# Two transformer blocks in fp32 on one core: small tiles moved so that the stationary operands start at multiples of 512 bytes

**Profile.** The page is one execution under the profiler, slowest core; times in us unless marked ns, Lnnn a source line. Parts: engine busy times, 40 slices in busy tenths (PEclk is TensorE's granted clock), DMA queues, the critical chain, the costliest instruction groups (busy, mean ns, idle before and its releaser), DMA issues.

```text
span 2622.8 us, 32127 instructions
## 1 busy us (share of the span) xinstructions
PE 2551.3 (97%) x12009; PEld 2110.6 (80%) x12009; DVE 2035.5 (78%) x2101; ACT 1295.5 (49%) x1456; POOL 0.2 (0%) x4
## 2 busy tenths in 40 slices
PE   5899999899999999999999999999999999999999
PEld 4788778788888888878988888887888888888887
DVE  6868788888888888887446666565688888888886
ACT  5344564444444445545445445444755555455554
POOL 0000000000000000000000000000000000000000
PEclk8999999999999999999999999999999999999999
DMA  9989879977776655654854444555455665556654
GB/s 343 358 280 327 326 272 346 239 274 256 257 259 215 198 192 193 199 194 142 252 165 145 145 145 157 177 193 176 160 177 194 200 198 192 192 195 200 197 193 144
DMA packets 268685, 568.22 MB, mean 217 GB/s; under 512 B 10401, under 2 KB 47135, under 8 KB 259248
## 3 DMA queue, kind: packets, MB, share of 16 engines
q1 hardware_dynamic: 266530, 563.83, 63.8%
q10 hardware_dynamic: 2064, 3.15, 1.0%
HBM read 561.69 MB, written 5.24 MB: 216 GB/s over the span
## 4 chain that ended last, share of the span: by engine, by line
PE 82%; DVE 5%; ACT 2%; issue 2%; DMA 0%; DVEq 0%; ACTq 0%
PE bank L1502 16%; PE bank L1504 15%; PE bank L1503 15%; PE bank L1910 9%; PE bank L1912 9%; PE bank L1911 9%; DVE wl L2321 2%; DVE TB L2321 1%; ACT wh L726 1%; PE bank L2141 1%; PE bank L1878 1%; PE bank L1457 1%; ACT wh L1137 1%; PE bank L2089 1%; PE bank L2124 0%
## 5 line engine op out<-in xcount | busy, mean ns | idle before, releaser
L2321 DVE TENSOR_TENSOR wl<-raw,wh 128x2048 fp32r<-128x2048 f32 (+4 forms) x506 | 982.9, 1948 | 393.0 <-ACT wh L726 374.4
L726 ACT ACTIVATE wh<-raw 128x2048 fp32r<-128x2048 f32 (+4 forms) x362 | 679.7, 1878 | 948.1 <-PE bank L1504 657.9
L1502 PE MATMUL bank<-wh,XTh 128*128 128x512 f32 (+4 forms) x1368 | 530.7, 388 | 10.1 <-DVE wl L2321 8.7
L1504 PE MATMUL bank<-wh,XTl 128*128 128x512 f32 (+4 forms) x1368 | 520.6, 381 | 0.0
L1503 PE MATMUL bank<-wl,XTh 128*128 128x512 f32 (+4 forms) x1368 | 519.5, 380 | 0.0
L1910 PE MATMUL bank<-wh,XTh 128*128 128x512 f32 x920 | 363.0, 395 | 1.8 <-DVE wl L2321 0.4
L1912 PE MATMUL bank<-wh,XTl 128*128 128x512 f32 x920 | 358.6, 390 | 0.0
L1911 PE MATMUL bank<-wl,XTh 128*128 128x512 f32 x920 | 358.3, 389 | 0.0
L1502 PEld LDWEIGHTS bank<-wh,XTh 128*128 128x128 f32 x1368 | 258.5, 189 | 60.0 <-DVE wl L2321 10.4
L1504 PEld LDWEIGHTS bank<-wh,XTl 128*128 128x128 f32 x1368 | 258.2, 189 | 43.3
L1503 PEld LDWEIGHTS bank<-wl,XTh 128*128 128x128 f32 x1368 | 258.8, 189 | 40.6 <-issue 0.5
(11 more groups left out here) (366 smaller groups left out, 2909.2 us busy)
## 6 DMA issues: line engine op xcount, KB each, us to landing
raw<-in_w_ada SPq DMA_DIRECT2D x64, 1024.0 KB, 5.6
raw<-in_w_in SPq DMA_DIRECT2D x48, 1024.0 KB, 5.2
raw<-in_w_ffn_gate SPq DMA_DIRECT2D x44, 1024.0 KB, 5.1
raw<-in_w_ffn_up SPq DMA_DIRECT2D x44, 1024.0 KB, 5.2
raw<-in_w_ffn_down SPq DMA_DIRECT2D x44, 1024.0 KB, 5.0
raw<-in_w_gate SPq DMA_DIRECT2D x44, 1024.0 KB, 5.1
raw<-in_w_up SPq DMA_DIRECT2D x44, 1024.0 KB, 5.1
raw<-in_w_down SPq DMA_DIRECT2D x44, 1024.0 KB, 5.1
```

What stands on the lines that cost most here:

```text
L726: act.activation(wh[:, st.lin % 2, 0:width], raw[:, st.raw % 4, 0:width], ACT.Copy).then_inc(hi_made, 1)
L1502: pe.matmul(out_, hi_t[:, k, rows], w[0][:, q, :], start=first and q == 0, stop=False)
L1504: mm = pe.matmul(out_, lo_t[:, k, rows], w[0][:, q, :], start=False, stop=last and q == n - 1)
L2321: return dve.tensor_tensor(out_, a, b, op)
```

**Starting point.**

- time, median of 3 runs: 2627.55 us
- span of the profiled execution: 2622.8 us
- TensorE matmul, busy: 2551.3 us (97%), 12009 matmuls
- TensorE weight load, busy: 2110.6 us (80%), 12009 loads
- VectorE / ScalarE, busy: 2035.5 us (78%) / 1295.5 us (49%)
- DMA: 568.22 MB, mean 217 GB/s
- matmuls of 512 columns with XTh, XTl: 3 x 952 and 3 x 920
- the same with HTh, HTl / H2h, H2l: 3 x 640 / 3 x 64
- the same with Sh, Sl: 3 x 288
- the same with MTh, MTl: 3 x 64

**Task.**

```python
# first block
ada = jax.nn.silu(c) @ w_ada + b_ada              # 2048 x 12288
z = h @ w_in                                      # then two mixers over 256 tokens
o = jnp.concatenate([o_mla, o_gla], axis=-1) @ w_out
f = (jax.nn.silu(h @ w_ffn_gate) * (h @ w_ffn_up)) @ w_ffn_down
# second block
z2 = h @ w_in_2                                   # then sparse attention and a pooling mixer
y = attn @ w_br_attn_2, pool @ w_br_pool_2        # gated sum of both
x = x + rms_norm(y @ w_mix_out_2)
x = x + rms_norm(cross_attention(h, mem, w_xq_2, w_xkv_2, w_xo_2))
f = (jax.nn.silu(h @ w_gate_2) * (h @ w_up_2)) @ w_down_2
```

**Patch.** The allocations modA, cT and mtmp (384 bytes in a partition) move ahead of X, and eps, one, rooted and xsq (128 bytes) move between ZB and MISC. The slabs (raw, wh, wl) stay 128 bytes past a multiple of 512. X, XTh, XTl, xkT, xv and ZB, with all that lies in it, go from 128 bytes past a multiple of 512 to a multiple. MISC and CON, with Sh and MTl in MISC, lay at a multiple and lie at one after it too. No instruction changes.

```diff
         raw = sb("raw", [P, 4, 2048])
         wh = sb("wh", [P, 2, 2048], F32R)
         wl = sb("wl", [P, 2, 2048], F32R)
+        modA = sb("modA", [P, 4, KT])
+        cT = sb("cT", [P, KT])
+        mtmp = sb("mtmp", [P, KT])
         X = sb("X", [P, RB, D])
         xt0 = base[0]
         XTh = sb("XTh", [P, KT, SEQ], F32R)
...
         zb = base[0]
         ZB = sb("ZB", [P, RB * Z2W])
+        eps = sb("eps", [P, 1])
+        one = sb("one", [P, 1])
+        rooted = sb("rooted", [P, 1])
+        xsq = sb("xsq", [P, RB, 4])
         misc = base[0]
+        assert misc % 512 == zb % 512 == xt0 % 512 == xt1 % 512 == 0
         MISC = sb("MISC", [P, 5120])
         con = base[0]
         CON = sb("CON", [P, CONST_W])
         vT = sb("vT", [P, P])
         bT = sb("bT", [P, P])
-        modA = sb("modA", [P, 4, KT])
-        cT = sb("cT", [P, KT])
         nstat = sb("nstat", [P, len(NORMS), 3, RB])
         psq = sb("psq", [P, len(POST), RB, 4])
-        eps = sb("eps", [P, 1])
-        one = sb("one", [P, 1])
-        mtmp = sb("mtmp", [P, KT])
-        rooted = sb("rooted", [P, 1])
-        xsq = sb("xsq", [P, RB, 4])
```

**Forecast.** TensorE was taken to bound the kernel, other engines' work unchanged; a gain of 6 us from lining up Sl, or nothing, made a few us at most. Forecast 2626 us, between 2585 and 2672.

**After the run.** New time over old: 1.0126, so slower.

The changed kernel takes 2659.46 us, median of 4 runs (2658.36 to 2661.46), against 2627.66 us before (4 runs). The ratio is 1.0126, 95% interval 1.0113 to 1.0138: slower by 32 us. The profiled execution spans 2656.4 us, 33.6 us more than before.

The account below looks back on a forecast made before the run.

Parts of the forecast that it names:

- What bounds the kernel: Whole kernel: TensorE sets the time, with 82% of the chain that ended last, and products follow each other without a gap.
- the load gains nothing from a boundary: Loads of stationary blocks on TensorE: 188 ns each at 128 or at 0, and hidden behind the products.
- The spacing of starts: TensorE products start every 227 to 234 ns; only a change in this spacing could pay or cost.
- the 6.9 ns: Stretch of 24 products with Sh and Sl: 233.8 ns each, against 226.9 ns with XTh and XTl.
- the cost of mixed places: Products with Sh at 0 and Sl at 128: lining up Sl gives back 864 x 6.9 ns = 6 us.
- other engines' work in that stretch: Products with Sh and Sl: other engines' work there causes the wider spacing, so nothing changes.
- the strongest way to the slower side: Stationary block placed unlike its slab modulo 512 stretches 7,728 other products: 53 us, about 2680 us; slower overall had chance 0.31.
- The 6 us that lining up Sl was to bring: 864 products with Sh and Sl: 6.9 ns each given back if mixed places were the cost.

**Why the prediction was wrong.**

The prediction was about 2626 us, next to no change; the kernel took 32 us more. The main cause: with slabs (the moving operand) 128 bytes past a multiple of 512 and stationary blocks at a multiple, the two operands of TensorE lie 128 bytes apart modulo 256, and the products of 512 columns with XTh, XTl, HTh, HTl, H2h and H2l then start about 232.5 instead of 227 ns apart. Some 7,600 such products lost 42 us in this way, TensorE's longer pauses shrank by 7.8 us, and the kernel went from 2627.66 to 2659.46 us. It is the distance, not the place: with the slabs moved to multiples of 512 as well the kernel took 2620.44 us at the same stationary places, and with the slabs alone moved, the stationary blocks staying where they had been fast, 2657.82 us. A cost of the boundary itself, or of the place of other engines' operands, can't give both. Nor do the distances depend on what VectorE and ScalarE do: where both are idle from 300 ns before a product with HTh, HTl, H2h or H2l to 100 ns after the next start, it is 226.9 ns before (117 distances) and 232.4 ns after (127).

Point by point:

- What bounds the kernel was right: TensorE stands for 87% of the chain that ended last, and VectorE (2035.5 us busy before, 2037.2 after), ScalarE (1295.5 and 1293.3) and the transfers (568.22 MB) kept their work.
- That the load gains nothing from a boundary, and that its time says nothing, was right: the median load of XTh and HTh takes 188 ns in every layout. The spacing of starts was named as the only thing that could pay or cost, and it was.
- The step that failed is the choice among causes of the 6.9 ns by which the products with Sh and Sl were spaced wider than their neighbours. Read as the cost of mixed places, or as other engines' work in that stretch, it gave a few us of gain or nothing, 2626 us. The runs showed the third reading, put down as the strongest way to the slower side: Sh lay 128 bytes from the slabs. Lined up with the slabs, or 256 bytes from them, the first-to-second product with Sh has a median spacing of 227 ns, against 233 before, with the same instructions on the other engines. The trace of the kernel before already spoke against the other engines' work: products with HTh, HTl, H2h and H2l start 226.7 ns apart there while VectorE and ScalarE both work (978 distances).
- That way was priced too high, at 53 us and 2680 us. The price per product, 6.9 ns from one stretch of 24, is 5.2 ns with XTh and XTl and 5.7 ns with HTh and HTl over the whole run; and the longer pauses shrank by 7.8 us. The range ended at 2672 us, below the 2680 us of this way, and no term of the sum gives that end. The 6 us that lining up Sl was to bring came as 1.5 us only, with Sh and Sl at one place, but both off the slabs; with the slabs moved to that place too it was 3.7 us.
- The rows read beforehand already held the sign. Products with an operand at another place than the rest, at the same clock, were dearer by 6.9 ns; the forecast read this against the boundary of 512 bytes, at which Sh lay, and against Sl, and left its place relative to the slab that streams against it as a rival only.

The Trainium skill's page "SBUF — State Buffer" (section "A bandwidth-pool intuition that's wrong (but worth ruling out)") lists for TensorE a "2nd independent read port for LDWEIGHTS" beside the moving operand's. By that the distance of the two operands should make no difference. The runs do not bear that out: 226.7 against 232.4 ns for the same pairs of a load and a product, by the distance alone. Here the measurement decides. What happens inside the memory or the array, and which of the two reads waits, no run here shows.

**What to carry to other kernels.**

Where TensorE is the limit and every product loads a new fp32 stationary block, look at where the moving and the stationary buffers start relative to each other: 0 and 256 bytes apart (modulo 512) were equally good here, 128 apart in either direction cost 2.3 to 2.5% of a product of 512 columns (226.7 to 232.4 ns with HTh). No run here tried other distances with 512 columns, and products of 320 columns showed no such cost. Aligning one side to a round number is no aim by itself; a small tile allocated between two large buffers can shift the distance by accident, so assert the difference of the two, not the place of one. Before a layout change, sort the trace by operand and compare the distances from start to start: a group that is 6 ns wider than its neighbours at the same clock is a place to look at its address beside that of the operand that streams.

**What the runs showed of the hardware that was not expected.**

- One moving operand out of place is enough for the whole loss. With wl alone moved by 384 bytes, so that one of three products streams from another place, the kernel took 2657.98 us, about as much as with all stationary blocks moved (2659.46 us); the distances from start to start became 235, 235 and 230 ns in one stretch with XTh.
- With both streamed operands 128 bytes from the stationary blocks the distances in a stretch with HTh wander between 228 and 241 ns, with a peak of 241 in every seventh product; lined up they are 226 or 227 ns.
- Shorter products hardly changed. Those of 320 columns stream blocks of 1280 bytes, five times 256, so the change put them 128 bytes off the stationary blocks too: 148.0 ns from start to start before and 148.1 after. Those of 454 columns, whose blocks of 1816 bytes begin at different places modulo 256, went from 208.0 to 207.7 ns. The cost is therefore shown for 512 columns alone, and why the others escape it stays open.
- Even lined up, products of 512 columns with HTh start 226.7 ns apart at the full granted clock. The Trainium skill's page "TensorE: Matmul & The Clock Gate" (section "Wait — 56ns, not 53.3ns?") has 215.7 ns for back-to-back matmuls of that width. What the other 11 ns are was not tried.
